# Stick-breaking attention: running sums on rounded parts of the softplus, hand-overs per PSUM bank

## What was changed

The softplus of a head is split into a part rounded to fp32r and the rest, also fp32r. The tiles of sums are gone: the sum over later tiles is now taken by TensorE with the matrix of -1 on every later tile, high and low part, so that the triangular and the full sums use 20 fp32r matmuls in place of f32 ones. Only the 16-key tile stays in f32. It is added on VectorE to a copy of tile 3 for the sums of the earlier tiles. The scores, the masks and the products with V are computed as before, but the banks are worked in the order (tiles 2, 3, 4), (1), (0), and every semaphore of the loop steps once per bank. The exponential and logarithm of ScalarE become three instructions each. Two constants in fp32r are made on ScalarE ahead of the loop in place of one memset on VectorE. The high parts lie in memory that had been set aside for dynamic DMA descriptors. Several semaphores elsewhere are merged with no change of order.

```diff
-    BASE = 16512
+    BASE, LOW = 16512, 1152
...
-    SP = place("sb_softplus", [P, 2, SB_W], F32, a_t)
+    SP = place("sb_softplus", [P, 2, SP_W], F32, a_t)
+    SPLO = place("sb_softplus_low", [P, 2, SP_W], F32R, a_t)
+    SPHI = place("sb_softplus_high", [P, 2, SP_W], F32R, LOW)
     SW = place("sb_weight", [P, 3, SB_W], F32, a_h + 2 * DT * SEQ * 4)
     SW3 = place("sb_weight3", [P, SB_W], F32, a_cond)
-    NONES = place("sb_neg_ones", [P, P], F32, a_cond + SB_W * 4)
+    NONES = place("sb_neg_ones", [P, P], F32R, a_cond + SB_W * 4)
+    TRI = place("sb_triangle", [P, P], F32R, a_cond + SB_W * 4 + 1536)
     IDM = place("sb_ident_mask", [P, 2, P], F32R, a_cond + SB_W * 4 + 512)
-    SS = place("sb_tile_sums", [P, 2, 816], F32, a_t + 2 * SB_W * 4)
...
-    SB_BANKS = [(0, 512, 0), (512, 912, 512), (912, 1344, 1024)]
+    SB_BANKS = [(912, 1344, 1024), (512, 912, 512), (0, 512, 0)]
+    SB_TILES = [(2, 3, 4), (1,), (0,)]
+    SP_AT, SP_T3 = [0, 512, 1056, 1328, 1472], 912
+    SP_BANKS = [(1056, 1488), (512, 912), (0, 512)]
+    SP_PARTS = [(912, 1472), (512, 912), (0, 512)]
 
...
+                act.activation(TRI[:], col("sb_tri", 0, P), ACT.Copy).then_inc(sb_const, 1)
+                act.activation(NONES[:], col("ones", 0, P), ACT.Copy, scale=-1.0).then_inc(sb_const, 1)
+                act.wait_ge(sb_const, 5)
 
                 def softplus_log(h):
 
-                    b_ = SP[:, h % 2]
-                    act.wait_ge(z_mm, h + 1)
-                    act.wait_ge(sb_const, 4)
                     if h >= 2:
-                        act.wait_ge(logw_mm, h - 1)
-                    for a, z, o in SB_BANKS:
-                        o += (h % 2) * 1536
-                        if z == SB_W:
-                            act.activation(SP[0:META, h % 2, z - META:z], PSF[0:META, o + z - a - META:o + z - a], ACT.Abs)
-                            z -= META
-                        ins = act.activation(SP[:, h % 2, a:z], PSF[:, o:o + z - a], ACT.Abs)
-                    ins.then_inc(abs_ready, 1)
-                    act.wait_ge(abs_ready, h + 1)
-                    act.activation(b_, b_, ACT.Exp, scale=-1.0).then_inc(act_step, 1)
-                    act.wait_ge(act_step, 8 + h + 1)
-                    act.activation(b_, b_, ACT.Ln, bias=1.0).then_inc(ln_ready, 1)
+                        act.wait_ge(logw_mm, 3 * (h - 1))
+                    for g, (a, z) in enumerate(SP_BANKS):
+                        o = (h % 2) * 1536 + SB_BANKS[g][2]
+                        act.wait_ge(z_mm, 3 * h + g + 1)
+                        w = z - a
+                        if g == 0:
+                            w -= META
+                            act.activation(SP[0:META, h % 2, z - META:z], PSF[0:META, o + w:o + w + META], ACT.Abs)
+                        act.activation(SP[:, h % 2, a:a + w], PSF[:, o:o + w], ACT.Abs).then_inc(abs_ready, 1)
+                        act.wait_ge(abs_ready, 3 * h + g + 1)
+                        b_ = SP[:, h % 2, a:z]
+                        act.activation(b_, b_, ACT.Exp, scale=-1.0).then_inc(act_step, 1)
+                        act.wait_ge(act_step, 8 + 3 * h + g + 1)
+                        act.activation(b_, b_, ACT.Ln, bias=1.0).then_inc(ln_ready, 1)
 
                 def weights(h):
 
-                    act.wait_ge(logw_mm, h + 1)
                     if h >= 4:
                         act.wait_ge(sb_pv, (h - 4) // 2 + 1)
-                    for a, z, o in SB_BANKS:
+                    for g, (a, z, o) in enumerate(SB_BANKS):
                         o += (h % 2) * 1536
-                        ins = act.activation(sb_w(h)[:, a:z], PSF[:, o:o + z - a], ACT.Exp)
-                    ins.then_inc(weight_ready, 1)
+                        act.wait_ge(logw_mm, 3 * h + g + 1)
+                        act.activation(sb_w(h)[:, a:z], PSF[:, o:o + z - a], ACT.Exp).then_inc(weight_ready, 1)
 
                 softplus_log(0)
                 for h in range(HEADS):
...
-                def softplus_sum(h):
-
-                    dve.wait_ge(ln_ready, h + 1)
-                    for a, z, o in SB_BANKS:
-                        o += (h % 2) * 1536
-                        rows = P
-                        if z == SB_W:
-                            dve.scalar_tensor_tensor(SP[0:META, h % 2, z - META:z], PSF[0:META, o + z - a - META:o + z - a], 0.0,
-                                                     SP[0:META, h % 2, z - META:z], ALU.max, ALU.add)
-                            z -= META
-                        ins = dve.scalar_tensor_tensor(SP[:, h % 2, a:z], PSF[:, o:o + z - a], 0.0, SP[:, h % 2, a:z],
-                                                       ALU.max, ALU.add)
-                    ins.then_inc(sp_ready, 1)
-                    dve.wait_ge(sp_ready, h + 1)
-                    sp = SP[:, h % 2]
-                    t3 = sb_sum(h, 3)
+                def softplus_parts(h):
+
+                    sp, hi, lo = SP[:, h % 2], SPHI[:, h % 2], SPLO[:, h % 2]
                     if h >= 2:
-                        dve.wait_ge(logw_mm, h - 1)
-                    dve.tensor_copy(t3[:, 0:P], sb_cols(sp, 3, SB_C0[3], SB_C0[4]))
-                    step(dve.tensor_copy(t3[:, P:], sb_cols(sp, 3, SB_C0[4], SEQ)))
-                    dve.tensor_tensor(t3[0:META, P:], t3[0:META, P:], sb_cols(sp, 4, SB_C0[4], SEQ, META), ALU.add)\
-                        .then_inc(sums_ready, 1)
-                    for j in (2, 1):
-                        t = sb_sum(h, j)
-                        dve.tensor_copy(t[:, 0:P], sb_cols(sp, j, SB_C0[j], SB_C0[j + 1]))
-                        dve.wait_ge(sums_ready, 3 * h + 3 - j)
-                        dve.tensor_tensor(t[:, P:], sb_cols(sp, j, SB_C0[j + 1], SEQ), sb_sum(h, j + 1), ALU.add)\
-                            .then_inc(sums_ready, 1)
+                        dve.wait_ge(logw_mm, 3 * (h - 1))
+                    for g, (a, z) in enumerate(SP_BANKS):
+                        o = (h % 2) * 1536 + SB_BANKS[g][2]
+                        dve.wait_ge(ln_ready, 3 * h + g + 1)
+                        w = z - a
+                        if g == 0:
+                            w -= META
+                            dve.scalar_tensor_tensor(sp[0:META, z - META:z], PSF[0:META, o + w:o + w + META], 0.0,
+                                                     sp[0:META, z - META:z], ALU.max, ALU.add)
+                        step(dve.scalar_tensor_tensor(sp[:, a:a + w], PSF[:, o:o + w], 0.0, sp[:, a:a + w], ALU.max, ALU.add))
+                        if g == 0:
+                            t3 = sp[0:META, SP_T3 + P:SP_T3 + P + META]
+                            step(dve.tensor_copy(sp[:, SP_T3:SP_T3 + P + META], sp_cols(sp, 3, SB_C0[3], SEQ)))
+                            step(dve.tensor_tensor(t3, t3, sp_cols(sp, 4, SB_C0[4], SEQ, META), ALU.add))
+                        a, z = SP_PARTS[g]
+                        step(dve.tensor_copy(hi[:, a:z], sp[:, a:z]))
+                        dve.tensor_tensor(lo[:, a:z], sp[:, a:z], hi[:, a:z].bitcast(F32), ALU.subtract).then_inc(sp_ready, 1)
 
...
                 def scores(h):
 
                     rows = slice((h % 2) * HD, (h % 2) * HD + HD)
-                    if h >= 2:
-                        pe.wait_ge(weight_ready, h - 1)
-                    for j, (a, z) in enumerate(SSD_TILES):
-                        c0 = SB_C0[j]
-                        pe.matmul(sb_psum(h, j, c0, SEQ, z - a), KK[rows, h // 2, a:z], QQ[rows, h // 2, c0:SEQ],
-                                  start=j < 3, stop=False, skip_group_check=True)
-                    for j in range(4):
-                        c0, c1 = SB_C0[j], P * j - META + P
-                        pe.matmul(sb_psum(h, j, c0, c1), IDM[:, 0], IDM[:, 1, P - (c1 - c0):P], start=False, stop=False,
-                                  skip_group_check=True)
-                    ins = pe.matmul(sb_psum(h, 4, SB_C0[4], SEQ, META), col("ident", 0, META, META), col("sb_mask", 0, META, META),
-                                    start=False, stop=False, skip_group_check=True)
-                    ins.then_inc(z_mm, 1)
+                    for g, tiles in enumerate(SB_TILES):
+                        if h >= 2:
+                            pe.wait_ge(weight_ready, 3 * (h - 2) + g + 1)
+                        for j in tiles:
+                            a, z = SSD_TILES[j]
+                            c0 = SB_C0[j]
+                            pe.matmul(sb_psum(h, j, c0, SEQ, z - a), KK[rows, h // 2, a:z], QQ[rows, h // 2, c0:SEQ],
+                                      start=j < 3, stop=False, skip_group_check=True)
+                        for j in tiles:
+                            if j == 4:
+                                ins = pe.matmul(sb_psum(h, 4, SB_C0[4], SEQ, META), col("ident", 0, META, META),
+                                                col("sb_mask", 0, META, META), start=False, stop=False, skip_group_check=True)
+                            else:
```

(140 more changed lines are left out.)

## The program it belongs to

```python
def stick_breaking_block(q_blk, k_ctx, v_ctx, q0):
    z = einsum('bthd,bshd->bhts', q_blk, k_ctx) * (SB_HEAD_DIM ** -0.5)
    before = arange(s_len)[None, :] < (q0 + arange(tq))[:, None]
    log_keep = where(before, log_sigmoid(-z), 0.0)
    csum = cumsum(log_keep, axis=-1)
    weights = where(before, exp(log_sigmoid(z) + csum[..., -1:] - csum), 0.0)
    return einsum('bhts,bshd->bthd', weights, v_ctx)
```

## The kernel as it stood

| what | value |
|---|---|
| time, median of three | 3761.57 us |
| profiled execution, span | 3755.4 us |
| TensorE busy, whole span | 3530.5 us (94%) |
| VectorE busy | 2183.8 us (58%) |
| ScalarE busy | 1434.2 us (38%) |
| GpSimd busy | 721.5 us (19%) |
| the head loop in the trace | 3530.3 to 3693.5 us |
| granted clock, 3530 to 3549 us | 0.55 |
| granted clock, 3549 to 3569 us | 0.83 |
| granted clock, 3569 to 3695 us | 1.00 |
| one head in the steady part | 9.34 us |
| VectorE, subtraction 128x512 into fp32r (L1262) | 0.678 us |
| VectorE, maximum and addition 128x512 (L1981) | 0.691 us |
| ScalarE, pass 128x1344 over softplus (L1181) | 1.323 us |

### Profiler output for the unedited kernel

One profiled execution on the slowest core, in us unless ns is written; L12 is line 12 of the kernel. 1 busy time (PEld: TensorE's weight loads), 2 busy tenths in 40 slices (PEclk: granted clock), 3 DMA queues, 4 the chain that ended last, 5 costly groups with the idle time before them and its releaser, 6 DMA issues.

```text
span 3755.4 us, 52062 instructions
## 1 busy us (share of the span) xinstructions
PE 3530.5 (94%) x19855; PEld 3030.4 (81%) x19855; DVE 2183.8 (58%) x3395; ACT 1434.2 (38%) x2510; POOL 721.5 (19%) x299
## 2 busy tenths in 40 slices
PE   6899999988999999999999898899998999899998
PEld 4899997856789999789999676788878898589656
DVE  6888875167488888788887429421226462541134
ACT  4433333157353333543334317432234423221353
POOL 1111112200211111211111220244442232034202
PEclk9999999999999999999999998999998999799899
DMA  6333332110233332433333220123332222022101
GB/s 227 107 124 123 124 120 86 62 36 1 91 118 116 121 117 97 157 109 116 113 113 119 82 70 17 46 90 100 96 95 68 62 79 68 1 73 90 62 1 56
DMA packets 94531, 333.55 MB, mean 89 GB/s; under 512 B 12272, under 2 KB 14576, under 8 KB 93424
## 3 DMA queue, kind: packets, MB, share of 16 engines
q1 hardware_dynamic: 91248, 316.28, 25.5%
q10 hardware_dynamic: 3072, 14.40, 1.0%
HBM read 322.12 MB, written 8.52 MB: 88 GB/s over the span
## 4 chain that ended last, share of the span: by engine, by line
PE 60%; issue 23%; POOL 6%; DVE 6%; ACT 3%; DMA 2%; SPq 0%; POOLq 0%; DVEq 0%; ACTq 0%
PE psum L2348 21%; PE psum L2227 14%; PE psum L2207 13%; POOL w_parts L668 6%; PE psum L2652 1%; PE psum L2668 1%; PE psum L2262 1%; PE psum L2677 1%; PE psum L2450 1%; PE psum L2121 1%; DMA mod_ring<-modw_dram 1%; PE psum L2424 1%; DVE normed L1302 1%; PE psum L2556 1%; DVE mod_products L1390 0%
## 5 line engine op out<-in xcount | busy, mean ns | idle before, releaser
L668 POOL TENSOR_TENSOR w_parts<-w_raw,w_parts 128x1024 fp32r<-128x1024 f32 x289 | 702.5, 2432 | 2929.2 <-ACT w_parts L708 2916.8
L2207 PE MATMUL psum<-h_parts,w_parts 128*128 128x264 f32 (+1 forms) x5712 | 958.2, 330 | 46.8 <-issue 11.8
L2207 PEld LDWEIGHTS psum<-h_parts,w_parts 128*128 128x128 f32 x5712 | 855.4, 191 | 144.4 <-issue 44.6
L708 ACT ACTIVATE w_parts<-w_raw 128x1024 fp32r<-128x1024 f32 x283 | 300.1, 1061 | 1123.7 <-PE psum L2207 722.5
L2227 PE MATMUL psum<-w_parts,hidden_parts 128*128 128x512 f32 x2904 | 668.3, 391 | 16.5 <-DVE hidden_parts L1262 9.6
L2227 PEld LDWEIGHTS psum<-w_parts,hidden_parts 128*128 128x128 f32 x2904 | 544.6, 188 | 135.6 <-issue 14.6
L2348 PE MATMUL psum<-h_parts,w_parts 128*128 128x384 f32 x2880 | 531.6, 336 | 16.4 <-ACT y_tok L855 14.1
L2348 PEld LDWEIGHTS psum<-h_parts,w_parts 128*128 128x128 f32 x2880 | 505.4, 189 | 20.0 <-issue 17.0
L874 ACT ACTIVATE w_parts<-psum 128x512 fp32r<-128x512 f32 x240 | 143.7, 599 | 367.9 <-PE psum L2348 147.9
L2348 PE MATMUL psum<-h_sums,w_parts 128*128 128x384 f32 x1440 | 268.9, 334 | 0.0
L2348 PEld LDWEIGHTS psum<-h_sums,w_parts 128*128 128x128 f32 x1440 | 251.3, 188 | 0.0
(11 more groups left out here) (352 smaller groups left out, 4121.1 us busy)
## 6 DMA issues: line engine op xcount, KB each, us to landing
w_raw<-wu_dram SPq DMA_DIRECT2D x295, 512.0 KB, 3.6
mod_ring<-modw_dram SPq DMA_DIRECT2D x128, 512.0 KB, 4.4
w_raw_pairs<-wg_dram SPq DMA_DIRECT2D x120, 512.0 KB, 3.7
kept_dram<-resid SPq DMA_DIRECT2D x2, 3136.0 KB, 9.9
resid<-kept_dram SPq DMA_DIRECT2D x16, 392.0 KB, 5.8
na_bias<-rpb_dram ACTq DMA_DIRECT2D x6, 896.0 KB, 4.7
four_dft<-four_dram ACTq DMA_DIRECT2D x2, 2048.0 KB, 8.1
mod_first_k<-modw_dram SPq DMA_DIRECT2D x7, 512.0 KB, 10.0
```

The lines of the kernel that those rows point to most:

```text
L668: pool.tensor_tensor(SPL[:, s % 2, 1], RAW[:, s % 2], SPL[:, s % 2, 0].bitcast(F32), ALU.subtract).then_inc(w_split, 1)
L708: act.activation(SPL[:, u % 2, 0], RAW[:, u % 2], ACT.Copy).then_inc(w_hi, 1)
L2207: ins = pe.matmul(PS[:, pair, PSO[a]:PSO[a] + z - a], w[:, wp, k], src[:, xp, k, t0 + a:t0 + z], start=k == 0 and n_ == 0, stop=k == KT - ...
```

## On the chip

Change in run time: +0.19%.

The changed kernel takes 3766.69 us (median of 20 runs, 3763.38 to 3775.98), the kernel before 3761.43 us in as many. The ratio is 1.0019, with a 95% interval of 1.0013 to 1.0026: slower, clear of the noise. The medians are 5.3 us apart (0.14%), and the measured time is outside the predicted range of 3738 to 3758 us. The profiled execution has a span of 3763.8 us.

A forecast was written before the change was run, and what follows sets the result against it. TensorE was taken to bound the head loop: about 8 us saved over steady heads, 3 to 4 at the first two, 2 to 3 at the last, less 0.6 for constants, about 14 in total; predicted 3748 us, range 3738 to 3758.

The forecast's parts named there:

- a gain of about 14 us: Whole program: about 8 us over 14 steady heads, 3 to 4 at the first two, 2 to 3 at the last, less 0.6.
- the new sums: TensorE's sums in the head loop: 3.45 us of fp32r matmuls plus about 0.45 of f32, 3.9 per head against 4.48.
- The last term: Small f32 matmuls that stay in TensorE's sums: about 0.45 us per head.
- the 20 fp32r matmuls: TensorE's new sums per head: eight of 144 columns, six of 272, four of 400, two of 512; 3.45 us in all.
- The price of 0.15 us for a short one: Short fp32r matmuls on TensorE: 0.15 us each, from four masks of 112 to 128 columns taking 0.59 us.
- the twelve steady heads: Steady part of the head loop: 0.6 us less per head, over 14 steady heads about 8 us.
- what stands ahead of them: First two heads, waiting for weights and partly at the low clock: hand-overs per bank return 3 to 4 us.
- the end: Last head of the loop: its softplus and weights drain sooner, returning 2 to 3 us.
- The two more constants: Ahead of the head loop: two more constants cost 0.6 us.
- The named risk: Head loop: VectorE's dependent chain exceeds TensorE's 8.7 us per head; at 9.8, kernel ends at 3766 us; no separate chance given.

## Afterwards

### Why the prediction was wrong

I forecast a gain of about 14 us; the kernel became 5 us slower. The step that failed is one that the prediction never wrote down: it priced the new sums (3.9 us per head, so 9.34 - 0.6 = 8.7 us for a head) at the full clock, because the steady loop before ran at 1.00. The runs showed 10.37 us per head, with the clock falling to half in every head of that stretch.

**The main cause: the clock falls again and again in the loop, and that costs about 26 us.** In the changed kernel TensorE's granted clock drops to half for about 3.4 to 7 us in every 10 to 20 us of the loop, each time (but for the one at the loop's start) as a head's scores end or within 1.5 us after; the products of the scores fill 64 of the array's 128 rows. The profile counts TensorE busy 19.00 of 19.00 us there; a mean clock of 0.81 over 3530 to 3705 us stands against 0.93 before. With the scores taken over all 128 rows (each then the sum of two heads' scores; same instructions and columns), the falls in the loop are gone, all but a first stretch of 7 us as it starts, and the program takes 3735.31 us instead of 3766.69. Part of that gain is another: a mask of 128 rows between products of 64 costs a pause, 0.25 us in place of 0.06. With the masks cut to 64 rows, which puts these pauses back, that kernel takes 3741.91 us, still without falls. The busy share could not have told this, since it counts the pauses around masks as busy. The loop is then 143.2 us long against 169.6 in the changed kernel: 26.4 us are the clock's (24.8 by the medians). The kernel before loses 6.7 us too (163.0 us with 64 rows, 156.3 with 128), in two low stretches that begin close to pauses of TensorE.

**What the change is worth on either side.** With the scores over 128 rows in both kernels the change shortens the loop by 156.3 - 143.2 = 13.1 us, its pauses included (16.1 us by the medians, 3758.01 and 3741.91). The clock takes back 26.4 - 6.7 = 19.7, which leaves the 6.6 us lost between the two loops (163.0 to 169.6); that these add up is no proof, since all come from the same four lengths. The time at the lower level gives a check from other rows. It is about 65 us of the changed loop, 24 before, 7 in the kernel before with 128 rows and 6 in the loop of 143.2 us. If work at half the clock takes twice as long, the low time costs (65 - 6) / 2 = 29.5 us where 26.4 was measured, and (24 - 7) / 2 = 8.5 where it was 6.7. These are estimates, and a little high, since not all of the low time is spent in matmuls that wait for nothing else.

**Terms of the sum.** The sums were to cost 3.9 us per head in place of 4.48. At the full clock, read from the run with 128 rows, they cost less: 0.63 + 0.22 + 0.41 + 0.43 + 0.51 + 0.80 + 0.46 = 3.46 us. The last term is the small f32 sums, as forecast; the 20 fp32r matmuls take 3.00 in place of 3.45. The price of 0.15 us for a short one was wrong: I had read it off four masks in a row (0.59 us), of which two, behind a product of 16 columns, take 0.37 in the changed kernel; two sums of 144 columns take 0.22 us, 0.11 each. Against that, the scores and masks, taken bank by bank, cost 0.61 us per head (3.98 in place of 3.37), which the prediction took as unchanged. Nearly all of that is the change of rows: with scores and masks both over 128 rows they cost 3.45 bank by bank, and going there from masks of 64 rows shortened the loop by 7.3 us. The two errors nearly cancel, which is luck: a steady head takes 8.80 us at the full clock against 9.34, 0.54 less, where 0.6 was forecast. Of the 13.1 us, by the starts of the scores, the twelve steady heads give 6.5 (8 forecast, for 14), what stands ahead of them 4.7 (3 to 4 forecast) and the end 1.9 (2 to 3 forecast). The two more constants lie ahead of the loop: TensorE's pause there grew from 3.6 to 4.0 us, 0.4 where 0.6 was forecast.

**The named risk did not come.** VectorE's longer chain was to be the way to a slower kernel. In the stretch of 19.00 us, 1.83 heads of 10.37, VectorE is busy 10.41 us, 5.7 per head, and ScalarE 11.68, 6.4 per head, and the chain of waits holds TensorE alone: TensorE never waits for VectorE there. The time forecast for that rival, 3766 us, came true for another reason.

**The hand-overs alone bring the falls; for the sums alone it is not shown.** With the hand-overs per bank, the new bank order and the masks between the scores, but f32 sums, the program took 3781.52 us, and the clock fell five times from 3569 us on with TensorE busy throughout. With the fp32r sums alone it took 3789.92 us at a mean clock of 0.72, but there TensorE waited, 1.4 to 2.9 us at a time, and its falls come in or behind such waits. With the masks moved behind all products, 3765.48 us, the falls stayed. The kernel before ran its steady part at 1.00 with the same 64 rows, so the half-filled scores alone do not bring the falls in a steady loop: what else it takes is open. So is whether it is the rows in use or the data in them that counts. The runs with 128 rows also computed with other numbers, and none had scores over 128 rows with zeros in half of them.

The Trainium skill, "TensorE: Matmul & The Clock Gate", section "HAM oscillation — how this bites in real kernels", explains repeated falls by pauses in which TensorE has no work. The start of the loop agrees: TensorE stood idle for 3.6 us ahead of it in the kernel before and 4.0 us in the changed one, and the clock fell 0.3 and 0.7 us after it began. The falls inside the changed loop disagree: the profile shows no idle time there (169.60 of 169.60 us busy), and filling the array's rows removed them. The opening page of the Trainium skill, "Trainium Kernel Development and Optimization", section "Performance Expectations", calls the busy time of matmuls a bad metric for how close a kernel is to roofline. The trace agrees: busy time rose from 18.75 to 19.00 us of 19.00 while fewer heads were done (1.83 in place of 2.03).

### What to carry to other kernels

A loop that TensorE bounds and that runs at the full clock need not keep it when its matmuls are replaced or reordered: look at the granted clock in short stretches after every such change, and price new matmuls at both levels. Where matmuls use half of the array's rows, as with heads of 64 features, they are the first suspects, and one run with all rows filled, whatever it computes, tells what the clock is worth; keep the other pauses in it as they were, or it counts them too (7.3 us of the loop here). Keep matmuls of equal row count together; a small one between two of another count can cost four times its own time.

### What was not expected of the hardware

- The clock fell with TensorE busy throughout (19.00 of 19.00 us at a mean of 0.86), and scores over 128 rows in place of 64 kept it at 1.00 in the steady loop.
- A mask of 112 or 128 columns cost 0.25 us between matmuls of another row count and 0.06 us between matmuls of its own. The weight loads ahead of the masks stood idle 23.9 us in the changed kernel, 4.4 us with 128 rows everywhere, and 22.3 us with masks of 64 rows among scores of 128.
- fp32r matmuls of 144 to 400 columns with one and the same weight matrix ran six in 0.80 us at the full clock, 0.13 each, below the 0.15 to 0.20 that I had read off the masks and the groups elsewhere in the program.
